# The weighted expert sum of a gathered mixture on TensorE: 64 x 32 tiles before, 128 x 64 tiles after

**Profile.** The page is one execution under the profiler, slowest core; times in us unless marked ns, Lnnn a source line. Parts: engine busy times, 40 slices in busy tenths (PEclk is TensorE's granted clock), DMA queues, the critical chain, the costliest instruction groups (busy, mean ns, idle before and its releaser), DMA issues.

```text
span 1941.0 us, 23897 instructions
## 1 busy us (share of the span) xinstructions
PE 1504.6 (78%) x8598; PEld 759.7 (39%) x8598; DVE 1325.4 (68%) x3538; ACT 664.0 (34%) x1236; POOL 608.9 (31%) x529
## 2 busy tenths in 40 slices
PE   7986777667788876777378978788985768767998
PEld 7565443225354433234045424332333223222453
DVE  4347777865789897875876578876766569744242
ACT  3223424333344255232241233521221245311472
POOL 1003323433243343433433333342333334422000
PEclk9988997679898988789589997679987985699999
DMA  6549999999998998999999999999999999999863
GB/s 227 178 139 412 416 417 418 420 417 417 396 416 344 396 417 337 388 419 416 421 410 410 418 418 405 361 404 418 419 417 370 417 418 406 421 417 413 321 233 121
DMA packets 128853, 729.28 MB, mean 376 GB/s; under 512 B 14688, under 2 KB 15872, under 8 KB 63200
## 3 DMA queue, kind: packets, MB, share of 16 engines
q0 software_dynamic: 74272, 537.80, 67.7%
q1 hardware_dynamic: 54464, 189.97, 25.6%
HBM read 725.61 MB, written 2.10 MB: 375 GB/s over the span
## 4 chain that ended last, share of the span: by engine, by line
PE 36%; DMA 29%; DVE 22%; issue 6%; ACT 5%; POOL 1%; SPq 0%; DVEq 0%; POOLq 0%; ACTq 0%
PE pa L928 20%; DMA uv_rows<-in_peer_uv,small 18%; DMA wbuf<-in_wt 11%; PE pb L928 9%; DVE uv_rows L2055 8%; PE py L928 7%; ACT area L1380 2%; ACT L1374 2%; POOL uv_rows L2301 1%; DVE tk L2064 1%; DVE tk L2065 1%; DVE area L2154 1%; ACT small L1380 1%; DVE small L2042 1%; DVE tk L2005 1%
## 5 line engine op out<-in xcount | busy, mean ns | idle before, releaser
L2301 POOL DMA_INDIRECT uv_rows<-in_peer_uv,small x512 | 601.5, 1175 | 1164.4 <-PE py L928 946.2
L2055 DVE CUSTOM_DVE_ANT_0 uv_rows<-uv_rows,xrep 128x1024 f32<-128x1024 f32 x512 | 615.0, 1223 | 205.4 <-DMA uv_rows<-in_peer_uv,small 200.2
L928 PE MATMUL py<-uv_rows,tk 64*32 64x512 f32 x4096 | 354.1, 755 | 278.4 <-DVE tk L2065 275.8
L928 PE MATMUL pa<-wbuf,area 128*128 128x512 f32 (+2 forms) x784 | 349.4, 596 | 46.0 <-DMA wbuf<-in_wt 43.2
L1380 ACT ACTIVATE small<-small 128x2 f32<-128x2 f32 (+4 forms) x327 | 70.3, 216 | 864.0 <-DVE small L2055 833.3
L1374 ACT ACT_TABLE_LOAD x250 | 320.8, 1283 | 5.4 <-DVE small L2187 1.0
L928 PE MATMUL pa<-area,wbuf 128*128 128x256 f32 (+2 forms) x1280 | 241.0, 348 | 21.8 <-issue 11.9
L928 PEld LDWEIGHTS pa<-area,wbuf 128*128 128x128 f32 x1280 | 206.7, 203 | 80.8 <-issue 43.9
L928 PEld LDWEIGHTS pa<-wbuf,area 128*128 128x128 f32 (+1 forms) x784 | 136.8, 192 | 258.0 <-issue 180.0
L928 PEld LDWEIGHTS py<-uv_rows,tk 64*32 64x32 f32 x4096 | 50.8, 115 | 426.3 <-DVE tk L2065 375.3
L928 PE MATMUL pb<-wbuf,area 128*128 128x512 f32 x304 | 152.6, 648 | 22.5 <-DMA wbuf<-in_wt 17.6
(11 more groups left out here) (255 smaller groups left out, 1233.1 us busy)
## 6 DMA issues: line engine op xcount, KB each, us to landing
wbuf<-in_wt SPq DMA_DIRECT2D x300, 512.0 KB
uv_rows<-in_wt SPq DMA_DIRECT2D x36, 512.0 KB, 5.5
uv_rows<-in_peer_uv,small POOLq DMA_INDIRECT x512
wbuf<-in_skT SPq DMA_DIRECT2D x11, 256.0 KB
h<-in_x SPq DMA_DIRECT2D x4, 512.0 KB
an<-in_x SPq DMA_DIRECT2D x3, 512.0 KB
out<-h SPq DMA_DIRECT2D x3, 512.0 KB, 8.3
area<-in_finw SPq DMA_DIRECT2D x2, 512.0 KB, 8.8
```

What stands on the lines that cost most here:

```text
L928: return nc.tensor.matmul(o, l, r, start=start, stop=stop, skip_group_check=True)
L2055: last = V.tensor_tensor_reduce(uv_rows[:, n % RING, 0:D], uv_rows[:, n % RING, 0:D], xrep[:, b % 2, n % TG, :], 1.0, 0.0, ALU.mult, ALU.a ...
L2301: nc.gpsimd.indirect_dma_start(uv_rows[:, n % RING, :], None, t["peer_uv"], bass.IndirectOffsetOnAxis(ap=expert_ids[:, c:c + 1].bitcast(U3 ...
```

**Timings so far.**

| what | before |
|---|---|
| time, median of 3 runs | 1940.59 us (1938.76 to 1942.81) |
| the profiled execution's own time | 1942.81 us |
| its span | 1941.0 us |
| PE busy | 1504.6 us (78%) |
| DVE busy | 1325.4 us (68%) |
| ACT busy | 664.0 us (34%) |
| POOL busy | 608.9 us (31%) |
| DMA | 729.28 MB, mean 376 GB/s |
| granted TensorE clock, mean | 0.86 |

**Task.**

```python
def one_block(xb):                       # xb: 128 tokens x 1024, already normalised
    ...                                  # top-k of the keys gives experts (128 x 128), gates = softmax
    u = u_table[experts]
    hid = jax.nn.gelu(jnp.einsum('nkd,nd->nk', u, xb).astype(jnp.float32), approximate=False) * gates
    return jnp.einsum('nk,nkd->nd', hid.astype(xb.dtype), v_table[experts])
```

**Patch.** Each weighted sum takes all 128 partitions of a gather at once and writes 64 tokens, with a 64-column stationary operand instead of two of 32. A gather now belongs to one half of the block's tokens: partitions 0 to 63 and 64 to 127 hold two experts for the same 64 tokens. So `psum_y[c]` holds a column half of all 128 tokens, and not a token half with its column halves in partitions. The mask and `mix_w` become 64 columns wide. The building of `xrep`, `gate` and `expert_ids` follows the new layout, with other numbers of partitions and of instructions, and the reads of `psum_y` become full-partition ones. The last block's squares are taken in another order, with a semaphore more (`y1_read`).

```diff
-Q = P // 4
...
-def side(r):
-    return slice(TOK * r, TOK * (r + 1))
-
-
-def quarter(q):
-    return slice(Q * q, Q * (q + 1))
...
-        mix_w = [cut(tk.take(BATCH * Q), BATCH, Q) for _ in range(2)]
+        mix_w = [cut(tk.take(BATCH * TOK), BATCH, TOK) for _ in range(2)]
...
-                    for r in range(2):
-                        for c in range(2):
-                            mm(psum_y[r][side(c), :], ident[:, side(r)], h1[:, b, W * c:W * (c + 1)], True, False)
+                    for c in range(2):
+                        mm(psum_y[c][:, :], ident, h1[:, b, W * c:W * (c + 1)], True, False)
                 pe.wait_ge(mix_ready, k + 1)
-                for m in range(TG):
-                    n = BATCH * k + m
+                for lo in range(0, BATCH, TG):
                     for c in range(2):
-                        for r in range(2):
-                            last = mm(psum_y[r][quarter(2 * c + m), :], mix_w[k % 2][side(r), m, :],
-                                      uv_rows[side(r), n % RING, D + W * c:D + W * (c + 1)], False, final)
+                        for i in range(lo, lo + TG):
+                            n = BATCH * k + i
+                            r = slice(TOK * (n % TG), TOK * (n % TG + 1))
+                            last = mm(psum_y[c][r, :], mix_w[k % 2][:, i, :],
+                                      uv_rows[:, n % RING, D + W * c:D + W * (c + 1)], False, final)
...
             def last_scales(b):
 
                 act.wait_ge(uv_free, gather_y(b))
+                for c in (1, 0):
+                    if c == 0:
+                        act.wait_ge(u_ready, 1)
+                    last = fn(yT_last[:, W * c:W * (c + 1)], psum_y[c][:, :], ACT.Square, accum_out=last_ss[:, 2 * c:2 * c + 1])
+                    if c == 1:
+                        last.then_inc(y1_read, 1)
                 for c in range(2):
                     act.wait_ge(u_ready, c + 1)
-                    fn(merged_last[:, W * c:W * (c + 1)], an[:, W * c:W * (c + 1)], ACT.Square,
-                       accum_out=last_ss[:, 2 * c + 1:2 * c + 2])
-                for r in range(2):
-                    for c in range(2):
-                        last = fn(yT_last[side(r), W * c:W * (c + 1)], psum_y[r][side(c), :], ACT.Square,
-                                  accum_out=last_ss[side(r), 2 * c:2 * c + 1])
+                    last = fn(merged_last[:, W * c:W * (c + 1)], an[:, W * c:W * (c + 1)], ACT.Square,
+                              accum_out=last_ss[:, 2 * c + 1:2 * c + 2])
                 last.then_inc(sq_done, 1)
                 act.wait_ge(ss_ready, 1)
                 step(fn(last_ln, last_tot[:, 0:1], ACT.Ln, scale=1.0 / D, bias=eps))
...
 
             def repeat_rows(b):
                 act.wait_ge(xn_done, b + 1)
-                for r in range(2):
-                    for m in range(TG):
-                        last = fn(xrep[quarter(2 * r + 1 - m), b % 2, m, :], xrep[quarter(2 * r + m), b % 2, m, :], ACT.Copy)
-                last.then_inc(xr_ready, 1)
+                fn(xrep[TOK:P, b % 2, 0, :], xrep[0:TOK, b % 2, 0, :], ACT.Copy)
+                fn(xrep[0:TOK, b % 2, 1, :], xrep[TOK:P, b % 2, 1, :], ACT.Copy).then_inc(xr_ready, 1)
 
             def gate_exps(g):
                 tables(ACT.Exp)
...
                 dve.wait_ge(xr_done, b + 1)
                 dve.wait_ge(ld_w, 16)
                 for m in range(TG):
-                    last = V.scalar_tensor_tensor(xrep[:, b % 2, m, :], h1[:, b, :], rs[:, 5 + b:6 + b], fw, ALU.mult, ALU.mult)
+                    tok = slice(TOK * m, TOK * (m + 1))
+                    last = V.scalar_tensor_tensor(xrep[tok, b % 2, m, :], h1[tok, b, :], rs[tok, 5 + b:6 + b], fw[tok, :],
+                                                  ALU.mult, ALU.mult)
                 last.then_inc(xn_done, 1)
 
             def top_part(g, part):
...
                     dve.wait_ge(gexp, g + 1)
                     step(V.reciprocal(gsum[:, g % 2, 1:2], gsum[:, g % 2, 0:1]))
                     at = TOP * (g % (2 * HP))
-                    V.tensor_scalar(gate[:, at:at + TOP], gexps[:, g % 2, :], gsum[:, g % 2, 1:2], None, ALU.mult)
-                    step(V.scalar_tensor_tensor(expert_ids[:, at:at + TOP], e01[:, 0, :], float(NK), e01[:, 1, :],
-                                                ALU.mult, ALU.add))
-                    for r in range(2):
-                        for m in range(TG):
-                            tok, to = quarter(2 * r + m), quarter(2 * r + 1 - m)
+                    for m in range(TG):
+                        tok = slice(TOK * m, TOK * (m + 1))
+                        for s_ in range(TG):
+                            to = slice(TOK * s_, TOK * (s_ + 1))
                             cols = slice(at + m, at + TOP, TG)
-                            V.tensor_scalar(gate[to, cols], gexps[tok, g % 2, 1 - m::TG], gsum[tok, g % 2, 1:2], None, ALU.mult)
-                            last = V.scalar_tensor_tensor(expert_ids[to, cols], e01[tok, 0, 1 - m::TG], float(NK),
-                                                          e01[tok, 1, 1 - m::TG], ALU.mult, ALU.add)
+                            V.tensor_scalar(gate[to, cols], gexps[tok, g % 2, s_::TG], gsum[tok, g % 2, 1:2], None, ALU.mult)
+                            last = V.scalar_tensor_tensor(expert_ids[to, cols], e01[tok, 0, s_::TG], float(NK),
+                                                          e01[tok, 1, s_::TG], ALU.mult, ALU.add)
                     last.then_inc(idx_ready, 1)
                     dve.wait_ge(idx_ready, g + 1)
 
...
                     dve.wait_ge(uv_free, BATCH * (k - 1))
                 at, col = BATCH * (k % 8), BATCH * k % (2 * SLOTS)
                 step(V.tensor_tensor(wcol[:, k % 2, :], dots[:, at:at + BATCH], gate[:, col:col + BATCH], ALU.mult))
-                V.tensor_tensor(mix_w[k % 2], token_mask.unsqueeze(1).broadcast_to([P, BATCH, Q]),
-                                wcol[:, k % 2, :].unsqueeze(2).broadcast_to([P, BATCH, Q]), ALU.mult).then_inc(mix_ready, 1)
+                V.tensor_tensor(mix_w[k % 2], token_mask.unsqueeze(1).broadcast_to([P, BATCH, TOK]),
+                                wcol[:, k % 2, :].unsqueeze(2).broadcast_to([P, BATCH, TOK]), ALU.mult).then_inc(mix_ready, 1)
 
             def take_sums(b):
                 dve.wait_ge(uv_free, gather_y(b))
-                for r in range(2):
-                    for c in range(2):
-                        last = V.tensor_copy(h1[side(r), b, W * c:W * (c + 1)], psum_y[r][side(c), :])
+                for c in range(2):
+                    last = V.tensor_copy(h1[:, b, W * c:W * (c + 1)], psum_y[c][:, :])
                 last.then_inc(y_free, 1)
 
             def last_rows_up(b):
...
                 dve.wait_ge(loaded, count)
                 dve.wait_ge(b_full, B_AT[("n3", b - 1)])
                 for c in range(2):
-                    for r in range(2):
-                        last = V.tensor_tensor(an[side(r), W * c:W * (c + 1)], psum_y[r][side(c), :],
-                                               weights[side(r), W * c:W * (c + 1)], ALU.mult)
-                    last.then_inc(u_ready, 1)
+                    if c == 1:
+                        dve.wait_ge(y1_read, 1)
+                    V.tensor_tensor(an[:, W * c:W * (c + 1)], psum_y[c][:, :], weights[:, W * c:W * (c + 1)], ALU.mult)\
+                        .then_inc(u_ready, 1)
                 weighted_columns(columns(hT_words, POST_OF[b]), P, normg2)
                 dve.wait_ge(sq_done, 1)
                 V.tensor_tensor(last_tot, last_ss[:, 0:2], last_ss[:, 2:4], ALU.add).then_inc(ss_ready, 1)
...
         "tri": np.where(q <= s, 0.0, NEG).astype(np.float32),
         "stri": np.where(q < s, 0.0, NEG).astype(np.float32),
         "iota": np.ascontiguousarray(np.broadcast_to(np.arange(TOP, dtype=np.float32), (P, TOP))),
-        "token_mask": np.ascontiguousarray(np.tile(np.eye(Q, dtype=np.float32), (4, 1))),
+        "token_mask": np.ascontiguousarray(np.tile(np.eye(TOK, dtype=np.float32), (TG, 1))),
     }
```

More of the change, by code:

```diff
@@ L555, in build @@
         fw = sb("fw", D)[:, :]
-        tk = Arena(sb("tk", 992 + 2 * BATCH * Q), 0, 992 + 2 * BATCH * Q)
+        tk = Arena(sb("tk", 992 + 2 * BATCH * TOK), 0, 992 + 2 * BATCH * TOK)
         small = Arena(sb("small", 1193), 0, 1193)
@@ L588, in build @@
         iota = small.take(TOP)
-        token_mask = small.take(Q)
+        token_mask = small.take(TOK)
         dots = small.take(8 * BATCH)
@@ L731, in build @@
         u_ready, sq_done, ss_ready, scales = sem("u_ready"), sem("sq_done"), sem("ss_ready"), sem("scales")
-        half_ready, hw_ready = sem("half_ready"), sem("hw_ready")
+        half_ready, hw_ready, y1_read = sem("half_ready"), sem("hw_ready"), sem("y1_read")
         block = ctx.enter_context(nc.Block())
```

**Estimate beforehand.** Gathers were taken to set the pace from about 150 to 1800 us, PE's speed setting when the next is issued. Spill, bubbles with lower clock, and mix weights less savings: 1940.6 + 85 - 7, about 2018 us, range 1975 to 2075.

**Outcome.** Slower: a run takes 1.2% more time than it did.

| | before | after |
|---|---|---|
| time, median | 1939.67 us (1936.10 to 1942.81, 4 runs) | 1962.25 us (1961.67 to 1966.66, 4 runs) |
| ratio | 1 | 1.0121, 95% interval 1.0099 to 1.0145 |
| span of the profiled execution | 1941.0 us | 1953.6 us |
| mean granted TensorE clock | 0.86 | 0.934 |
| TensorE busy | 1504.6 us | 1634.3 us |

The kernel is 22.6 us slower by the medians, and the interval leaves 1 out. The profiled execution after took 1955.42 us, less than any of the four in the median, and that of before, 1942.81 us, was the longest of its four. So the traces show 12.6 us of the difference and not all of it.

The account below looks back on a forecast made before the run.

Parts of the forecast that it names:

- TensorE's longer step: In each weighted sum, eight records on 128 x 64 tiles, two side by side, take 0.9 us more at full clock.
- The spill: In 30 us windows already above 24 us of PE work, 5 us more spills past the gathers: about 40 us.
- The clock: A lower granted clock, together with bubbles between mix weights and matmuls, costs perhaps as much again as the 40 us.
- the step's growth: The weighted sum's 0.9 us growth, scaled by the lower granted clock: about 1.1 us a step, 280 us over 256 steps.
- The bubbles: Between mix weights and matmuls, gaps that together with a lower clock cost perhaps as much again as the 40 us.
- The mix weights: On DVE, they double to 128 columns, some 0.07 us more a step on the same path.
- the sum of 85 us: Total slowdown added to 1940.6 us for spill, bubbles with a lower clock, and mix weights, before 7 us given back.
- the other edits: Fewer half-partition copies of py, two repeats less on ACT and fewer index copies give back under 10 us.
- The prediction's rival: The eight-buffer ring keeps gathers about 18 us in flight, so PE's idle time takes all growth: 1940 us; same 0.07.

**Why the direction was right and the size wrong.**

**What costs the time is TensorE's longer step; nothing else in the change has a cost that shows.** A step's weighted sum holds TensorE for 1.87 us after the change and for about 1.02 before, 0.85 us more at full clock and 218 us over 256 steps. With the changed kernel's matmuls cut to half their columns, and all its other edits kept, a step took 1.02 us again and the kernel 1938.7 us, for 1939.2 us before. With the old 64 x 32 matmuls issued twice, and no other edit, a step took 1.87 us and the kernel 1968.9 us. The changed kernel itself took 1962.25 us, 22.6 us more than before, and the 95% interval of the ratio (1.0099 to 1.0145) leaves 1 out. The prediction had this step right: it read 0.9 us from the records, as two tiles side by side in place of eight.

**The size was wrong: about 78 us were forecast and 22.6 measured.** These terms of the sum were off.

1. *The spill.* The prediction added 5 us of TensorE work to each 30 us window, called what went over about 29 us lost, and summed 40 us. In the dense stretch from 1020 to 1140 us, which gave about 14 of those 40, TensorE went from 110.3 to 119.3 us busy, the transfers kept their pace (415 GB/s before, 416 after), and from the 265th gather to the 321st the kernel took 185.1 us for 184.9. With gathers of half the bytes the same change cost 13.0 us between the same two gathers (184.9 for 171.9 us). So the reckoning held where the gathers don't set the pace, and where they do, a window full of TensorE work was not a window behind them. A ring of eight buffers, with a gather 17.8 us under way at one point before, is what can carry the delay over; no other ring size was run. In the stretch from 600 to 690 us, which gave about 8 of the 40, the loss was there: 7.3 us from the 141st gather to the 169th (95.0 for 87.7 us). Here half the bytes made no difference to the kernel before (87.4 us), so the gathers did not hide the step.

2. *The clock.* The prediction added "perhaps as much again", another 40 us, for bubbles and a lower clock, and it scaled the step's growth to 1.1 us, 280 us in all, by the low clock of before. The clock went the other way, from 0.86 to 0.934 on the mean. The weighted sum was busy for 206.7 us more, 0.81 us a step, and the other matmuls for 77 us less. That the clock goes with the longer step was shown from both sides: it was 0.864 with the half columns and 0.934 with the old tiles issued twice. The Trainium skill says in TensorE: Matmul & The Clock Gate, section "What's actually happening", that activity releases the throttle; the rise with more matmul work agrees with it, but one stretch doesn't, in which TensorE was busy for 40 of 40 us and stayed at 1.2 GHz (see the last section). What the rise is worth in time is less: with one equally long matmul added in 95 light steps, on the whole array or on 64 x 64 of it, the first kernel had the higher clock (0.911 for 0.882), 55 us less of busy time, and was 5.3 us faster (1942.4 for 1947.7 us), or 8.4 us by the two profiled executions. An estimate by these ratios for the 77 us here is 7 to 12 us.

3. *The bubbles.* The idle time before the weighted sum that ended with the mix weights fell, from 275.8 to 208.1 us; the longer step took the place of waits.

4. *The mix weights.* They took 67 ns more each (292 for 225), as forecast, which is 17 us of VectorE's time over 256 steps; the sum of 85 us leaves about 5 for them beside twice 40. VectorE was busy for only 3.4 us more in all, and with the step put back to 1.02 us the two kernels were within 0.2%, so this and the other edits made no difference that shows.

**Where the longer step went.** In the two profiled executions the weighted sum was busy for 206.7 us more. Of these, 77 were made up by the other matmuls, which ran at a higher clock, 117 came out of TensorE's idle time (436.4 us before, 319.3 after), and 12.6 lengthened the kernel. Part of the idle time is the gathers' doing: with gathers of half the bytes, DMA share 0.78 in place of about 1.0, the same change cost 76.1 us (1769.1 to 1845.3 us), so the gathers' pace hides about 54 us of what would show without them. The rest falls into idle time and the higher clock in either case (the mean clock rose from 0.877 to 0.942 there too); how it divides between the two was not taken apart. The prediction's rival, that later freeing never empties the queue and all growth falls into idle time, was right for the dense stretch and nearer than its own sum, but it isn't true whole.

Of the 13.6 us that the changed kernel took more from its first gather to its last, 7.3 lie in the one stretch above. How the rest of the 22.6 us divides isn't settled, as the traces show only 12.6 of them.

**What to carry to other kernels.**

When an engine beside the limiting transfers gets more work, don't call every full window a loss: ask first whether the transfers set the pace in that stretch. A kernel with half the bytes in each transfer tells it: between the same two gathers it took 13.0 us less where the change then cost nothing (0.2 us), and the same time where the change cost 7.3 us. That TensorE and VectorE are both near full is not a sign to go by: from 1380 to 1410 us they were busy for 28.47 and 25.52 of 30 us before, and the transfers moved 419 GB/s before and after. Price TensorE's added time by the start of the next instruction, and not at the low clock of light stretches, since the added work may raise that clock. Matmuls added only to raise the clock paid in no run here: the best of them, on the whole array in 95 light steps, left the time where it was (ratio 1.0012, 0.9999 to 1.0024).

**What the runs showed of the hardware that was not expected.**

- In these runs the granted clock went with the part of the array that the matmuls use, and not only with how long the engine is busy. With two 64 x 64 matmuls added to each light step, whose stationary operand was zero, TensorE was busy for 40 of 40 us (950 to 990 us) and stayed at 1.2 GHz. With one matmul added to each, the identity as its stationary operand, the mean clock was 0.911 on the whole array and 0.882 on 64 x 64. From 930 to 960 us the first was busy for 16.09 us at a clock of 0.89 and the second for 22.76 us at 0.50.
- Equal busy time at two clocks: from 1590 to 1680 us TensorE was busy for 66.51 us before and after, at a granted clock of 0.52 and 0.83. In this stretch the weighted sum's matmuls are the only ones that differ between the two kernels; why the clock differs with the same busy time was only seen and not taken apart.
- Added matmul time cost at most a fifth of itself with full gathers: 22.6 of 218 us for the change, 29.7 of 218 for the tiles issued twice, 34.2 of 177 and 95.0 of 472 for pairs of added 64 x 64 matmuls, and of 88 us 3.4 for one on the whole array and 8.7 for one on 64 x 64. With gathers of half the bytes it was a third, 76.1 of 218.
